# Inverses of a chunked delta rule: the 32x32 diagonal blocks solved by substitution on VectorE, TensorE merging twice

## What was changed

Only `delta_inverse` changes. All eight tiles are handled at once instead of in two rounds of four. The masks by block size go, and so do the 16x16 squarings. VectorE multiplies three times a tile; ScalarE gathers the four 32x32 diagonal blocks of each matrix so that, after VectorE's transposition of 32x32 squares, each of the 128 partitions holds one whole block of 1024 elements. VectorE then inverts all 128 blocks together by 31 steps of substitution, a product and an addition in each. Two more transpositions and copies put the inverted blocks back in their places, once as Y (the inverse times beta) and once as X (its transpose). TensorE then merges twice, 32 to 64 and 64 to 128; the products of the first merge have 64 columns, and those of the second are 64x64. The mask of the exponents comes as one product of 512 columns for a tile instead of four of 128. The results, the queries' products among them, lie where they lay.

```diff
-    PAIR = 2
-    LANES = PAIR * DIRS
-    ROUNDS = TB // PAIR
...
-    names = ("E", "N", "D", "Dt", "D2", "D2t", "D4", "Z")
-    room = [m.w[:, i * LANES * W:(i + 1) * LANES * W] for i in range(6)] + [m.arena[:, 20480:20480 + LANES * W], m.scratch[:]]
...
+    LANES, SUB, HALF = DIRS * TB, 32, P // 2
+    SLOTS = P // SUB // 2 * TB * GH
+    units = lambda i, n: m.w[:, i * W:(i + n) * W]
+    by_lane = lambda x: x.rearrange("p (n h c) -> p n h c", n=LANES, h=GH)
+    heads = lambda x: x.rearrange("p (h c) -> p h c", h=GH)
+    off, query, x = by_lane(units(0, 8)), by_lane(units(8, 8)), by_lane(units(8, 8))
+    decay = [heads(units(16 + i, 1)) for i in range(4)]
+    scaled = [heads(m.scratch[:, i * W:(i + 1) * W]) for i in range(4)]
+    y = m.inverse.rearrange("p n (h c) -> p n h c", h=GH)
+    compact, turned = m.w[:, 20 * W:22 * W], m.w[:, 22 * W:24 * W]
+    product, solved = m.arena[:, 20480:20480 + 2 * W], m.arena[:, 20480 + 2 * W:20480 + 4 * W]
+    z1 = units(16, 4).rearrange("p (n h c) -> p n h c", n=LANES, h=GH)
+    z2 = product.rearrange("p (t h c) -> p t h c", t=TB, h=GH)
+    beta_of_slot, nothing = m.small[:, 0:SLOTS], m.small[:, SLOTS:SLOTS + 1]
...
-        steps = ["exponents", "turned_qk", "turned_D", "D2", "D2t", "D4", "D4t", "D8", "Y1", "Y2", "Y3"]
-        for b_ in (16, 32, 64):
-            steps += [f"X{b_}", f"Z{b_}", f"J{b_}"]
...
+            for n in range(LANES):
+                d, t = divmod(n, TB)
+                if n >= 3:
+                    pe.wait_ge(exp_done, n - 2)
+                to = heads(m.bank[:, n % 3, :])
+                mask = m.causal_bf if d == 0 else m.strict_bf
+                nc.tensor.matmul(to, m.ident_neg[:], spread(mask[:], GH), start=True, stop=False)
                 for h in range(GH):
-                    last = nc.tensor.matmul(to[:, h, :], heads(operand(left, d, b))[:, h, :], heads(operand(right, d, b))[:, h, :],
-                                            start=True, stop=True)
-                last.then_inc(pe_done[d], 1)
...
+            for n in range(LANES):
+                pe.wait_ge(query_ready, n + 1)
+                if n >= 5:
+                    pe.wait_ge(exp_done, LANES)
                 for h in range(GH):
-                    last = nc.tensor.transpose(m.bank[:, bank(n, d), h * P:(h + 1) * P], heads(src)[:, h, :], m.ident)
...
+                    last = nc.tensor.transpose(m.bank[:, (3 + n) % 8, h * P:(h + 1) * P], query[:, n, h, :], m.ident)
+                last.then_inc(qk_turned, 1)
...
+            pe.wait_ge(qk_copied, LANES)
+            for k in range(4):
+                d = direction(k)
+                pe.wait_ge(y_copied, 4 * (d + 1))
+                for i, n in enumerate(lanes_of(k)):
                     for h in range(GH):
...
-                for n, left, right, needs in (
-                        ("D2", "Dt", "D", ("turned_D",)), ("D2t", "D", "Dt", ()),
-                        ("D4", "D2t", "D2", ("D2", "D2t")), ("D4t", "D2", "D2t", ()),
-                        ("D8", "D4t", "D4", ("D4", "D4t")),
-                        ("Y1", "D2", "Y", ()), ("Y2", "D4", "Y", ("Y1",)), ("Y3", "D8", "Y", ("D8", "Y2"))):
-                    for d in range(LANES):
-                        product(n, d, b, left, right, needs)
...
-                for size, before in ((16, "Y3"), (32, "J16"), (64, "J32")):
-                    for d in range(LANES):
-                        turn(f"X{size}", d, b, result(b, d), (before,))
-                    for d in range(LANES):
-                        off = {16: "D", 32: "D2", 64: "D4"}[size]
-                        product(f"Z{size}", d, b, off, "Y", ())
-                    for d in range(LANES):
-                        product(f"J{size}", d, b, "X", "Z", (f"X{size}", f"Z{size}"))
...
+                        last = nc.tensor.matmul(z1_bank(k)[:, i, h, :], off[:, n, h, :], later(d, y[:, n, h, :]), start=True, stop=True)
+                last.then_inc(z1_done, 1)
+            for k in range(4):
+                d = direction(k)
+                pe.wait_ge(z1_copied_dve if k % 2 else z1_copied_act, k // 2 + 1)
+                pe.wait_ge(x_copied, 4 * (d + 1))
+                if k >= 2:
+                    pe.wait_ge(y_filled, k - 1)
+                for i, n in enumerate(lanes_of(k)):
+                    for h in range(GH):
+                        last = nc.tensor.matmul(fill_bank(k, 0)[:, i, h, :], x[:, n, h, :], z1[:, n, h, :], start=True, stop=True)
+                last.then_inc(y_done, 1)
+                if k >= 2:
+                    pe.wait_ge(x_filled, k - 1)
+                for i, n in enumerate(lanes_of(k)):
+                    for h in range(GH):
+                        last = nc.tensor.matmul(fill_bank(k, 1)[0:HALF, i, h, :], z1[:, n, h, :], earlier(d, x[:, n, h, :]), start=True, stop=True)
+                last.then_inc(x_done, 1)
+            for t in range(TB):
+                pe.wait_ge(y_filled, 2 * (t // 2 + 1))
+                for d in range(DIRS):
+                    early, late = halves(d)
+                    n = d * TB + t
+                    for h in range(GH):
+                        last = nc.tensor.matmul(m.bank[early, t, h * HALF:(h + 1) * HALF], off[late, n, h, early], y[late, n, h, late],
+                                                start=True, stop=True)
+                last.then_inc(z2_done, 1)
+            pe.wait_ge(x_filled, 4)
+            for t in range(TB):
+                pe.wait_ge(z2_copied, t + 1)
...
+                    early, late = halves(d)
+                    n = d * TB + t
+                    for h in range(GH):
+                        last = nc.tensor.matmul(m.bank[early, 4 + t, h * HALF:(h + 1) * HALF], x[early, n, h, early], z2[early, t, h, :],
+                                                start=True, stop=True)
+                last.then_inc(corner_done, 1)
...
-                for n, to in (("turned_qk", None), ("D2", "D2"), ("D4", "D4"), ("D8", "D8"), ("X16", "X"), ("Z16", "Z"),
-                              ("X32", "X"), ("Z32", "Z"), ("X64", "X"), ("Z64", "Z")):
-                    for d in range(LANES):
-                        wait_made(act, n, d, b)
-                        dst = m.qk_t[:, dir_of(d) * TB + block_of(b, d), :] if to is None else buf[d][to]
-                        nc.scalar.copy(dst, m.bank[:, bank(n, d), :]).then_inc(act_done[d], 1)
+            def gather(n):
+                d, t = divmod(n, TB)
+                act.wait_ge(off_ready, n + 1)
+                of_slot = compact.rearrange("p (s c) -> p s c", c=SUB)
+                for b in range(4):
+                    at_ = b % 2 * TB * GH + t * GH
+                    last = nc.scalar.copy(of_slot[group(d, b), at_:at_ + GH, :], scaled[n % 4][sub(b), :, sub(b)])
+                last.then_inc(gathered, 1)
+
+            for n in range(LANES):
+                d, t = divmod(n, TB)
+                act.wait_ge(exponents_done, n + 1)
+                if n >= 4:
+                    act.wait_ge(query_ready, n - 3)
+                for h in range(GH):
+                    r = gate_row(d, h)
+                    last = nc.scalar.activation(decay[n % 4][:, h, :], m.bank[:, n % 3, h * P:(h + 1) * P], ACT.Exp,
+                                                bias=m.g_tok[:, t, r:r + 1], scale=-1.0)
+                last.then_inc(exp_done, 1)
+                if n >= 1:
+                    gather(n - 1)
+            gather(LANES - 1)
+            for n in range(LANES):
+                act.wait_ge(qk_turned, n + 1)
+                nc.scalar.copy(m.qk_t[:, n, :], m.bank[:, (3 + n) % 8, :]).then_inc(qk_copied, 1)
+            act.wait_ge(zero_ready, 1)
+            zeros = nothing.broadcast_to([P, 2 * W])
+            for i in range(4):
+                last = nc.scalar.copy(m.inverse[:, 2 * i:2 * i + 2, :].rearrange("p n c -> p (n c)"), zeros)
+            last.then_inc(y_zeroed, 1)
+            for i in range(4):
+                last = nc.scalar.copy(units(8 + 2 * i, 2), zeros)
+            last.then_inc(x_zeroed, 1)
+            act.wait_ge(x_zeroed, 1)
+            for d in range(DIRS):
+                act.wait_ge(x_turned, d + 1)
+                for b in range(4):
+                    nc.scalar.copy(x[sub(b), d * TB:(d + 1) * TB, :, sub(b)].rearrange("p n h c -> p (n h) c"),
+                                   of_slot[group(d, b), slots(b), :]).then_inc(x_copied, 1)
+            act.wait_ge(x_copied, 8)
+            for k in range(0, 4, 2):
+                act.wait_ge(z1_done, k + 1)
+                n = lanes_of(k)[0]
+                nc.scalar.copy(z1[:, n:n + 2], z1_bank(k)).then_inc(z1_copied_act, 1)
...
+            for t in range(TB):
+                act.wait_ge(z2_done, t + 1)
+                nc.scalar.copy(z2[:, t], heads(m.bank[:, t, 0:GH * HALF])).then_inc(z2_copied, 1)
...
+            for n in range(LANES):
+                d, t = divmod(n, TB)
+                dve.wait_ge(exp_done, n + 1)
```

(184 more changed lines are left out.)

43 lines of the change are left out of this document (1 added, 42 removed).

## The program it belongs to

```python
g = jnp.cumsum(g, axis=-1)
decay = jnp.exp(jnp.where(incl, g[..., :, None] - g[..., None, :], -jnp.inf))
k_beta = k * beta[..., None]
a_mat = jnp.where(strict, jnp.einsum("bhncd,bhnsd->bhncs", k_beta, k) * decay, 0.0)
t_mat = lax.linalg.triangular_solve(eye + a_mat, jnp.broadcast_to(eye, a_mat.shape),
                                    left_side=True, lower=True)
u = jnp.einsum("bhncs,bhnse->bhnce", t_mat, v * beta[..., None])
w = jnp.einsum("bhncs,bhnsd->bhncd", t_mat, k_beta * jnp.exp(g)[..., None])
qk = jnp.where(incl, jnp.einsum("bhncd,bhnsd->bhncs", q, k) * decay, 0.0)
```

## Where the time went without the edit

| what | value |
|---|---|
| time, median of 3 runs | 4984.55 us (4983.95 to 4985.74) |
| profiled execution: its time, its span | 4987.29 us, 4985.4 us |
| PE busy in the whole span | 4374.5 us (88%) |
| DVE busy | 2723.1 us (55%) |
| ACT busy | 1478.4 us (30%) |
| POOL busy | 1141.7 us (23%) |
| the stage that the diff touches, first to last instruction | about 3221.6 to 3397.3 us |

### Profiler output for the unedited kernel

The page is one execution under the profiler, slowest core; times in us unless marked ns, Lnnn a source line. Parts: engine busy times, 40 slices in busy tenths (PEclk is TensorE's granted clock), DMA queues, the critical chain, the costliest instruction groups (busy, mean ns, idle before and its releaser), DMA issues. The chain is left out here.

```text
span 4985.4 us, 55048 instructions
## 1 busy us (share of the span) xinstructions
PE 4374.5 (88%) x19408; PEld 3089.9 (62%) x19408; DVE 2723.1 (55%) x4849; ACT 1478.4 (30%) x2612; POOL 1141.7 (23%) x1177
## 2 busy tenths in 40 slices
PE   7999888999999999799999997888957777777777
PEld 6888656878878878557878876587722222222222
DVE  4424567444444344585454343865666676676664
ACT  3222445232222222463232222322322222222222
POOL 0000103000000002020000000000167777777775
PEclk9999889999999999789999998888979999999999
DMA  3222001222322221003222221001289999999998
GB/s 117 100 93 99 31 1 52 95 91 93 101 85 101 97 90 60 18 8 101 95 85 101 84 94 42 1 1 43 72 334 409 409 410 409 409 406 403 408 403 330
DMA packets 199930, 795.24 MB, mean 160 GB/s; under 512 B 23728, under 2 KB 24240, under 8 KB 186544
## 3 DMA queue, kind: packets, MB, share of 16 engines
q0 software_dynamic: 147456, 536.94, 27.2%
q1 hardware_dynamic: 52272, 255.77, 15.0%
HBM read 790.52 MB, written 2.10 MB: 159 GB/s over the span
## 5 line engine op out<-in xcount | busy, mean ns | idle before, releaser
L3362 PE MATMUL bank<-arena 128*128 128x512 f32 x2016 | 993.9, 618 | 333.4 <-DMA arena<-peer_v,arena 333.1
L109 PE MATMUL bank<-arena_rounded,weights_rounded 128*128 128x512 f32 (+1 forms) x3072 | 1202.6, 391 | 17.2 <-DVE weights_rounded L1685 6.5
L111 PE MATMUL bank<-arena_rounded,weights_rounded 128*128 128x512 f32 (+1 forms) x3072 | 1198.5, 390 | 0.0
L3362 PEld LDWEIGHTS bank<-arena 128*128 128x128 f32 x2016 | 344.8, 189 | 978.2 <-DMA arena<-peer_v,arena 723.0
L110 PE MATMUL bank<-h_t_rounded,weights_rounded 128*128 128x512 f32 x1872 | 729.6, 390 | 0.0
L109 PEld LDWEIGHTS bank<-arena_rounded,weights_rounded 128*128 128x128 f32 x3072 | 577.6, 188 | 144.1 <-issue 9.4
L111 PEld LDWEIGHTS bank<-arena_rounded,weights_rounded 128*128 128x128 f32 x3072 | 577.5, 188 | 123.8
L3326 POOL DMA_INDIRECT weights<-peer_u,arena x512 | 481.9, 941 | 275.2 <-issue 123.1
L3326 POOL DMA_INDIRECT arena<-peer_v,arena x512 | 484.9, 947 | 208.0 <-issue 118.9
L3386 ACT ACTIVATE arena<-const_sb,arena 128x128 f32<-128x128 f32 x504 | 190.1, 397 | 958.8 <-PE bank L3362 641.6
L110 PE MATMUL bank<-arena_rounded,weights_rounded 128*128 128x512 f32 (+1 forms) x1200 | 469.7, 391 | 0.0
(11 more groups left out here) (497 smaller groups left out, 5971.3 us busy)
## 6 DMA issues: line engine op xcount, KB each, us to landing
weights<-ffn_wi SPq DMA_DIRECT2D x80, 1024.0 KB, 4.8
weights<-ffn_wo SPq DMA_DIRECT2D x88, 512.0 KB, 3.6
weights<-merge_w SPq DMA_DIRECT2D x48, 768.0 KB, 4.2
weights<-w_in_tok SPq DMA_DIRECT2D x12, 1488.0 KB, 6.2
weights<-w_in_fm SPq DMA_DIRECT2D x30, 512.0 KB, 3.6
arena<-ffn_wi SPq DMA_DIRECT2D x8, 1024.0 KB, 8.1
arena<-w_in_qk SPq DMA_DIRECT2D x16, 512.0 KB, 3.6
weights<-w_out SPq DMA_DIRECT2D x16, 512.0 KB, 4.3
```

The lines of the kernel that those rows point to most:

```text
L109: nc.tensor.matmul(out, left[0], right[0], start=start, stop=False)
L111: return nc.tensor.matmul(out, left[1], right[0], start=False, stop=stop)
L3362: last = nc.tensor.matmul(m.bank[:, PE_BANK[t % 2] + b, :], diagonal[:, n, :], row_v[n][:, b * SEQ:(b + 1) * SEQ], start=False, stop=stop)
```

## On the chip

Faster: a run takes 1.4% less time than it did.

The kernel takes 4912.36 us (median of 6 runs, 4909.78 to 4921.6) instead of 4985.43 us (median of 6): 0.9856 of the time before, 95% interval 0.9843 to 0.9868, so 73 us less. The profiled execution took 4910.16 us with a span of 4908.3 us.

The account below looks back on a forecast made before the run. TensorE was taken to bound the stage, overlapped by no other; decay 33, gathering 4, solve 23, putting back 10 and merges 40 us sum to 110 against 176, saving 66 (4919 us). With some kept for waits: 4922 us, range 4895 to 4948.

Parts of the forecast that it names:

- The bound and the path: Stage of `delta_inverse`: TensorE, busy 158 of 175.9 us, bounds it; no other stage overlaps, so its saving is the kernel's.
- The solve, 23 us: VectorE's substitution: 62 chained operations over 2 x 5456 elements, 11.4 us, plus 62 x 0.19 with gaps, 23 us in all.
- The decay with the gathering and the first transpositions, 37 us: Start of the stage: eight tiles with start and tail 33 us, then gathering the last tile and transposing 4 us.
- the price of a tile, 3.6 us: Decay: a head's gate product takes 0.79 us at the low clock; with the mask about 3.6 us a tile.
- The feared waits between chained operations: Solve, in the slower case: each chained VectorE step costs 1.4 us instead of 0.37, from its wait and strided operands.
- The putting back, 10 us: After the solve: four transpositions of about 1.2 us and eight products of 0.69 us, 10 us.
- the price of a transposition of 64x1024, 1.2 us: Putting the inverted blocks back: each of four VectorE transpositions was priced at about 1.2 us.
- The merges, 40 us: TensorE's 96 + 64 products at 0.23 us, with copies 32 us; the first at the low clock, so 40 us.
- the price of a product at the full clock: Merges: 0.23 us a product of two records, from 32 dense ones in 3.74 us; half-width ones no cheaper.
- The way to be slower: Solve 87 us at 1.4 us a chained step, merges 64 us at low clock: stage 198 us, kernel 5007; slower, chance 0.04.

## Review

### Why the prediction was right, and where its terms were off

**Main cause.** The kernel got 73 us faster because the inverses of the 32x32 diagonal blocks left TensorE's serial chain. In the kernel before, eleven product steps in each of two rounds, with their masks, took 49 us a round, 98 us in all; with those steps left out, the stage shrank from 175.7 to 94.6 us. Gathering done, VectorE's transpositions, its 31 steps of substitution and the putting back take 40.8 us for all 128 blocks. That trade gives 57 of the 72.5 us by which the stage got shorter; a shorter decay gives 16, and the merges give nothing, because the first of them ran at half the clock.

**The bound and the path: right.** The prediction took TensorE to bound a stage that nothing overlaps, so that what the stage saves the kernel saves. The stage lost 72.5 us and the medians differ by 73.1.

**The solve, 23 us: right.** It was priced from single VectorE operations, 0.16 us plus 1.04 ns an element, 62 operations over 10,912 elements, with a gap of 0.03 us. It ran in 23.3 us, its operation of 256 elements in 0.42 us. The feared waits between chained operations are not there. With the substitution left out, though, the stage took only 18.5 us less, since ScalarE's zeroing, hidden before, then held VectorE up for 4 us.

**The decay with the gathering and the first transpositions, 37 us: too long, 26.9 measured.** The step that failed is the price of a tile, 3.6 us. It was read off rows where a gate product takes 0.79 us and alternates with a narrow mask; without the masks between them four such products overlap and take 2.08 us together, and a tile takes 2.55. With four narrow masks put back into the changed kernel a tile took 3.79 us and the decay 32.9 us, 10 us more. The wide mask alone, in the kernel of before, saved only 3.8 us, because VectorE's five products (3.24 us a tile) then set the pace: the two parts of the change need each other. How the remaining 6 us or so of the decay's gain divide between fewer VectorE products and one round instead of two was not isolated.

**The putting back, 10 us: too short, 13.3 measured.** The step that failed is the price of a transposition of 64x1024, 1.2 us, what a product of as many elements would take; it takes 1.9 us, and there are four of them.

The Trainium skill, page "Vector Engine (DVE) Microarchitecture Reference", section 3.8, says of the reorder array's 32x32 transposition that it is "Pipelined to sustain one element per cycle per lane". The transpositions here do not reach that: about 1.9 us for 1024 elements a lane is 1.9 ns each, while a product here costs 1.04 ns an element. All of them read or write in steps of 32 elements, and no run separates these steps from the transposition itself; for the price of this kernel's transpositions the measurement decides.

**The merges, 40 us: right in sum, wrong in the parts.** The prediction had 32 us at the full clock and 8 us more for a slow beginning. Its own price does not give the 32 us: 160 products at 0.23 us are 37 us before any copy. In fact TensorE, idle for 33 us around the solve, ran the whole first merge at half clock: 32.2 us at a granted clock of 0.50, then 7.5 us for the second. With products that nobody reads put in, 116 during the solve and 18 directly before these 32.2 us, both merges took 24 us at a clock of 1.00 (17.3 and 6.9), and the stage 90.0 us. It was the 18 behind which the merge ran at 1.00: after the 116 TensorE stood idle for 4 us, and the 16 records of the merge that came next ran at 0.50 (the 18 alone were not run). So the price of a product at the full clock, 0.12 us for each of its two records, was too high for three of the five kinds of product (0.07 us where the weight load has 64 columns, 0.04 us for the two kinds of 64x64), the time at the low clock too low, and it is luck that the two errors cancelled. That half-wide products are no cheaper was right for the two kinds with a weight load of 128 columns: at the low clock 16 such loads take 3.49 us and pace the products, at the full clock 48 half-wide records take 5.47 us, 0.114 each, as in the dense products of full width before (3.74 us for 32). Where the load has 64 columns, 16 loads take 1.78 us at the low clock, half as long.

The Trainium skill, page "TensorE: Matmul & The Clock Gate", Part 2, on the phases of a matmul, says that the time of a weight load scales with its columns and that rows do not matter. The trace agrees, at the low clock: 3.49 against 1.78 us for 16 loads of 128 and of 64 columns, and 0.22 us for a load of 128 columns both with 128 rows (3.49 us for 16) and with the 36 rows of the gate products (1.78 us for 8).

**The way to be slower** asked for 1.4 us for each chained operation; the longest took 0.42 us. It also asked for merges that stay at the low clock, 64 us in all; the first merge did stay there, but the two took 39.7 us.

### What to carry to other kernels

A serial chain of small products with a copy behind each can cost more than the same work as substitution on VectorE, once the blocks are laid one to a partition so that all of them share each operation; price that from the stage's own rows, operation by operation. When work leaves TensorE, look at the clock of the products that stay: here they came to the merge at half clock after the idle solve, which cost 13 us of the stage, and products that nobody reads, run directly before them, gave these back, while a gap of 4 us behind such products lost the clock again. A part that gains little alone (3.8 us) can be worth 10 us once another part has taken the next limit away.

### What the runs showed of the hardware

The same half-wide products kept whichever clock they found. After the idle solve they ran 32 us, PE busy in 22.00 of the last 22.00 us, at a granted clock of 0.50, 1.2 GHz, and it did not rise; with 18 products of 128 columns running directly before them they ran 17.3 us at 1.00, 2.4 GHz, and it did not fall. The clock had risen while those 18 ran: the 16 half-wide records ahead of them, which came after 4.0 us of idle time, still ran at 0.50. The windows of the kernel after, in the solve, in the first merge, and in the second:

```profile
3244.00:3269.80 25.80, 0.00 (x0) 0.00 (x0) 23.65 (x64) 10.02 (x13) 0.00 (x0) 0.59 0.00 0
...
3293.30:3315.30 22.00, 22.00 (x130) 21.14 (x129) 4.05 (x9) 2.17 (x6) 0.00 (x0) 0.50 0.00 1
3315.30:3323.00 7.70, 5.76 (x130) 5.55 (x128) 3.38 (x8) 2.21 (x6) 0.00 (x0) 0.88 0.01 2
```

The Trainium skill, page "TensorE: Matmul & The Clock Gate", Part 1, says that the default state is throttled and that activity releases the throttle. The idle solve agrees with the first half; the first merge, 32 us of activity with hardly a gap at 0.50, does not show the second; the 18 products of 128 columns, during which the clock rose to 1.00, do. What released it at the second merge of the kernel after, whose 64x64 products follow each other in about 0.05 us, is left open.
